# Down-projection weights issued by ScalarE instead of SyncE in a mixture-of-experts block

### Which function is being tuned?

```python
def moe_ffn(h, w_router, b_router, w_up, b_up, w_down, b_down):
    ...
    def expert_block(args):
        xb, e = args
        u = xb @ w_up[e] + b_up[e]
        glu = jnp.minimum(u[:, :D_FF], SWIGLU_LIMIT)
        lin = jnp.clip(u[:, D_FF:], -SWIGLU_LIMIT, SWIGLU_LIMIT)
        act = glu * jax.nn.sigmoid(SWIGLU_ALPHA * glu) * (lin + 1.0)
        return act @ w_down[e] + b_down[e]
    ...
    y = y_pad.reshape(cap, D)[dest] * gate[order][:, None].astype(t.dtype)
    return jax.ops.segment_sum(y, tok, num_segments=N).reshape(B, S, D)
```

### Which lines change?

SyncE's list of chunks keeps its numbering and leaves out the down chunks of runs 1 to 30. ScalarE issues them in its own hardware queue: four after the gates of a run, ahead of the copy of the next run's rows. It reads the expert's number from the same list and waits on the same counter. Its loop is written out, so that the run's number is a constant.

```diff
@@ -572,6 +572,8 @@
                 for c in range(UP_CHUNKS if up else DOWN_CHUNKS):
                     n = issued[0]
                     issued[0] += 1
+                    if 2 * PER_EXPERT <= n < MAIN - DOWN_CHUNKS and not up:
+                        continue
                     if n >= MOE_RING:
                         sp_.wait_ge(chunk_used, n - MOE_RING + 1)
@@ -1467,11 +1469,19 @@
+            def load_down(r):
+                e = a.value_load(order_i[0:1, r.n:r.n + 1], min_val=0, max_val=NE - 1)
+                for c in range(DOWN_CHUNKS):
+                    a.wait_ge(chunk_used, r.times(PER_EXPERT, 2 * UP_CHUNKS + c) - MOE_RING + 1)
+                    s = slot_of(r, 2 * UP_CHUNKS + c)
+                    a.dma_start(moe_slot[s], down_chunk(e, c)).then_inc(chunk_in[s], 16)
+
             def iteration(r, more=True):
                 results(r + -1, r + -1, 2 * UP_CHUNKS)
                 hidden_out_A(r)
                 gates(r + 1)
                 if more:
+                    load_down(r + 1)
                     rows_out_A(r + 2)
@@ -1479,13 +1489,10 @@
             gates(Run(1))
+            a.wait_ge(lists_ready, 1)
+            load_down(Run(1))
             rows_out_A(Run(2))
-            for n in range(1, LOOP_FROM):
-                iteration(Run(n))
-            with a.Fori(0, LOOP_TURNS) as turn:
-                for u in range(3):
-                    iteration(Run(LOOP_FROM + u, turn))
-            for n in range(LOOP_TO, LAST - 1):
+            for n in range(1, LAST - 1):
                 iteration(Run(n))
```

### What does the profiler show before the change?

One profiled execution on the slowest core, in us unless ns is written; L12 is line 12 of the kernel. 1 busy time (PEld: TensorE's weight loads), 2 busy tenths in 40 slices (PEclk: granted clock), 3 DMA queues, 4 the chain that ended last, 5 costly groups with the idle time before them and its releaser, 6 DMA issues.

```text
span 1547.5 us, 27496 instructions
## 1 busy us (share of the span) xinstructions
PE 1486.3 (96%) x10874; PEld 617.6 (40%) x10874; DVE 505.4 (33%) x1340; ACT 247.3 (16%) x556; POOL 174.9 (11%) x191
## 2 busy tenths in 40 slices
PE   9999999999999999998999999999999999999997
PEld 5444476545544444322333242333333334333332
DVE  3224345331124544313332232322223222242223
ACT  3023433311112110101010011010001100011002
POOL 1000000070000002010101111011110111101110
PEclk9999999999999999999999999999999999999999
DMA  6311041053144989999999999999999999999995
GB/s 249 109 54 55 1 163 55 1 177 115 60 158 164 356 340 406 410 407 410 409 415 407 405 403 408 416 409 410 410 405 417 411 413 414 404 416 413 409 409 211
DMA packets 87350, 468.36 MB, mean 303 GB/s; under 512 B 12174, under 2 KB 12274, under 8 KB 37984
## 3 DMA queue, kind: packets, MB, share of 16 engines
q1 hardware_dynamic: 76056, 443.73, 70.6%
q0 software_dynamic: 11104, 22.93, 5.6%
q10 hardware_dynamic: 72, 0.02, 0.0%
HBM read 454.46 MB, written 16.91 MB: 305 GB/s over the span
## 4 chain that ended last, share of the span: by engine, by line
PE 49%; SPq 30%; DMA 16%; issue 2%; DVE 2%; ACT 0%; DVEq 0%; POOL 0%; POOLq 0%; ACTq 0%
SPq L588 29%; PE banks L850 25%; PE banks L910 8%; DMA arena<-in_w_down 6%; PE banks L967 4%; DMA ring<-in_w_up 4%; PE banks L934 3%; DMA ring<-in_w_down 2%; DMA x_res<-in_w_up 2%; DMA arena<-in_w_up 2%; PE banks L977 1%; PE banks L1148 1%; PE banks L1131 1%; PE banks L1060 1%; PE banks L1018 1%
## 5 line engine op out<-in xcount | busy, mean ns | idle before, releaser
L850 PE MATMUL banks<-ring,actT 128*128 128x512 f32 x448 | 198.6, 594 | 1.0 <-DVEq L468 1.0
L910 PE MATMUL banks<-arena 128*32 128x512 f32 x1544 | 173.2, 594 | 3.8 <-DMA arena<-in_w_up 3.8
L1872 DVE TENSOR_SCALAR tokA<-banks 64x512 f32<-64x512 f32 x64 | 43.7, 683 | 380.6 <-PE banks L910 373.5
L910 PE MATMUL banks<-ring,arena 128*32 128x512 f32 x1344 | 149.2, 593 | 1.6 <-DMA ring<-in_w_up 1.6
L736 POOL DMA_INDIRECT arena<-h_rows,arena x31 | 32.9, 1062 | 818.6 <-DVE arena L1843 794.2
L850 PEld LDWEIGHTS banks<-ring,actT 128*128 128x128 f32 x448 | 83.0, 191 | 93.8 <-issue 91.4
L1447 ACT ACTIVATE tokA<-tokA 128x512 f32<-128x512 f32 x32 | 20.2, 631 | 482.4 <-DVE tokA L1872 482.4
L967 PE MATMUL banks<-ring,arena 128*32 128x512 f32 x768 | 93.3, 593 | 3.4 <-DMA ring<-in_w_down 3.3
L934 PE MATMUL banks<-ring,arena 128*32 128x512 f32 x656 | 82.5, 604 | 10.9 <-DMA ring<-in_w_up 10.9
L967 PE MATMUL banks<-arena 128*32 128x512 f32 x736 | 90.0, 593 | 2.7 <-DMA arena<-in_w_down 2.6
L910 PEld LDWEIGHTS banks<-arena 128*32 128x32 f32 x1544 | 47.9, 110 | 110.5 <-issue 100.1
(11 more groups left out here) (377 smaller groups left out, 1683.9 us busy)
## 6 DMA issues: line engine op xcount, KB each, us to landing
arena<-in_w_up SPq DMA_DIRECT2D x98, 1024.0 KB
ring<-in_w_up SPq DMA_DIRECT2D x96, 1024.0 KB
ring<-in_w_down SPq DMA_DIRECT2D x48, 1024.0 KB
arena<-in_w_down SPq DMA_DIRECT2D x46, 1024.0 KB
x_res<-in_w_up SPq DMA_DIRECT2D x32, 1024.0 KB
actT<-in_w_up SPq DMA_DIRECT2D x30, 1024.0 KB
actT<-in_w_down SPq DMA_DIRECT2D x18, 1024.0 KB
x_res<-in_w_down SPq DMA_DIRECT2D x16, 1024.0 KB
```

Of the source, the lines that this page charges most:

```text
L850: mm = pe.matmul(o, lhsT, rhs, start=(k == 0), stop=(k == KT - 1))
L910: mm = pe.matmul(bank[g][32 * t:32 * t + 32, :], lhsT, w[:, 512 * t:512 * t + 512], start=False, stop=(k == KT - 1))
L1872: v.tensor_scalar(gluA[64 * g:64 * g + 64, :], bank[g][0:64, :], LIMIT, None, ALU.min).then_inc(gluA_ready, 1)
```

### How fast was the old version?

| what | value |
|---|---|
| measured, median of 3 runs | 1551.17 us (1551.02 to 1554.05) |
| profiled execution, own time | 1549.31 us |
| its span | 1547.5 us |
| PE busy | 1486.3 us, 96% |
| DVE, ACT, POOL busy | 505.4, 247.3, 174.9 us |
| DMA, mean over the span | 303 GB/s, 468.36 MB |
| chain that ended last | PE 49%, SPq 30%, DMA 16% |

### What was predicted before the run?

From 560 us on transfers bound the kernel, with TensorE only some 4% behind. Issue work and late requests on a shared wire together cost 0.5 us a run net: 30 x 0.5 = 15 us, 1551 + 15 = 1566 us, range 1546 to 1600 us.

### What happened to the run time?

Slower: a run takes 1.1% more time than it did.

The kernel is slower: 1568.46 us (1566.83 to 1569.92) against 1551.04 us, ratio 1.0109 with a 95% interval of [1.0098, 1.012]. The profiled execution took 1567.37 us, its span is 1565.6 us, 18.1 us more than before. The bytes are the same (468.37 against 468.36 MB).

A forecast was written before the change was run, and what follows sets the result against it.

The forecast's parts named there:

- the wire bounds the stream: Expert weight stream from 560 us on: DMA engines busy 1.02 at 410 and 411 GB/s; same bytes, so the floor stays.
- the rival: Expert weight stream: two queues lift 410 to about 420 GB/s, saving 22 us, ending at 1529 us; chance of faster 0.17.
- ScalarE's issue time: Between a run's gates and the next rows' copy: four issues take 7 us, costing about 4 us over three runs.
- late requests and a wire shared with up weights that are wanted sooner: Down weights requested some 14 us after slots came free; in wide stretches engines may run dry 1 to 2 us a run.
- the issue term: ScalarE's four issues before the next rows' copy: about 7 us, costing TensorE about 4 us over three runs.

The follow-up runs named there:

- run 1: A run inside the kernel, not a follow-up kernel; after the change its four down chunks were asked for 11 us late.
- run 6: A run inside the kernel, not a follow-up kernel; its copy of hidden rows stands at 714.95 in the kernel before.
- run 22: A narrow run inside the kernel, not a follow-up kernel; its copy of hidden rows stands at 1240.49 in the kernel before.
- run 25: A narrow run inside the kernel, not a follow-up kernel; its copy of hidden rows stands at 1337.26 in the kernel before.
- run 31: A narrow run inside the kernel, not a follow-up kernel; its copy of hidden rows stands at 1521.73 in the kernel before.

### Why the time was forecast well and the reasons were not

The forecast was 1566 us and 1568.46 us was measured. The direction and the size held; of the terms behind them one was wrong outright, and the other was of the right kind but counted in the wrong way. That the size came out is luck. The main cause of the loss, 10.5 of 17.4 us, is that down chunks in a second queue arrive ahead of up chunks that TensorE wants sooner.

**Right: the wire bounds the stream and two queues do not widen it.** It was said that the transfers set the floor of the expert phase and that this floor stays. From 900 to 1500 us the kernel moved 410 and 411 GB/s before and 409 and 410 after, with the DMA engines (the wire) busy 1.02 of the time in both; the rival, 1529 us by a rate of 420 GB/s, did not come. The Trainium skill, "DMA: Bandwidth & Descriptors", section "Issuing engines are not separate DMA queues", says that all issuers share the same 16 engines and that a second issuer saves only issue time; the trace agrees with its 409 and 410 GB/s.

**Wrong: ScalarE's issue time.** It was said that four issues take about 7 us, by SyncE's 1.97 us for one, and make TensorE wait 4 us in three runs for its rows. An issue took 0.34 us, also directly behind another; four with what lies between held the copy back by 1.96 us in a wide run, where the rows were ready 4.5 us before TensorE wanted them, and over all runs TensorE's weight loads waited for them once, for 1.0 us. SyncE's own issues of up chunks fell from 1.99 to 0.33 us once its queue held fewer chunks. A duration that was most likely a wait for room was read as a price of work. The term is zero within 1.6 us: with ScalarE issuing for runs 6 to 20 the kernel took 1551.5 us, the time of the kernel before (ratio 1.0 [0.999, 1.001]), which also clears the written-out loop.

**Right in kind, wrong in form: late requests and a wire shared with up weights that are wanted sooner.** Together with the issue term they were put at 0.5 us a run, with no sum behind that figure. It is no cost a run. Two separate amounts make up the 17.4 us.

The first, about 7 us, is lost once. At the start no requests are waiting in the queues, and run 1's down chunks were asked for after its gates, at 571.6 us, instead of from 560.2 us on. SyncE's up chunks alone did not fill the time: from 562 to 573 us the wire moved 40 GB/s instead of 390. With the requests of all runs ahead of the gates, still by ScalarE, it moved 395 GB/s there and the kernel took 1561.36 us; with SyncE issuing for runs 1 to 5 it took 1561.47 us, 10.5 us above the kernel before. The forecast had the DMA engines run dry in the wide runs, 1 to 2 us each; in the trace they were busy 1.02 of the time there.

The second, about 10.5 us, is the main one, and it is a matter of order. In one queue the chunks land about as TensorE wants them. With two, down chunks take their share of the wire at once and pass up chunks that are wanted sooner. After the change TensorE waited for no down chunk at all, but up to 4.7 us for an up chunk. What lies ready too early is by estimate the four down chunks of a run, 1 MB each at 410 GB/s, 4 x 2.56 = 10.2 us of wire; by the copies of the hidden rows TensorE ran 4.9 to 9.7 us late with ScalarE issuing for runs 6 to 20 and 8.4 to 11.2 us late with runs 25 to 30. The wire stays full, so nothing is lost yet; TensorE just runs behind it. At the end of the stream this debt of order must be paid. In both kernels TensorE takes the down-projections of the last two runs after the last up-projection. Before, that up-projection had its last chunk some time ahead of the end of the stream, and the down chunks landed while TensorE computed; after, down chunks land first and the last up chunk near the end, and both down-projections still lie ahead of TensorE. Together with the loss of the start, the last up-projection ended 18.7 us later than before, and from there both kernels take the same time (37.2 and 37.8 us). That the debt is due only at the end is shown by a pair of kernels: ScalarE issuing for runs 6 to 20 alone cost 0.0 us, issuing for runs 25 to 30 alone cost 10.9 us. After a return to one queue TensorE catches up: in the first of these it was 6.3 us late at run 6, still 3.8 us at run 22 and level at run 25. The lower clock is not the main cause: over the span the mean granted clock was 0.994 in the kernel that lost 10.9 us and 0.991 in the one that lost nothing.

That 15 us were forecast and 17.4 us measured is therefore luck and no proof of the sum: part of it was put on an engine that cost nothing, and all of it was spread over thirty runs, while the loss is taken at the start and at the end.

The Trainium skill, "DMA: Bandwidth & Descriptors", section "Queues, rings and completion order", says that each DMA engine goes round the queues that have work for it, a packet from one, then a packet from the next. The trace agrees: with both queues loaded, from 1505 to 1520 us, SyncE's moved 2.87 MB and ScalarE's 2.88 MB.

### What carries over to other kernels?

Where one queue delivers chunks in the order of their use and the wire is the bound, a second queue changes the order and not the rate: ask which chunk lands last before the tail, since a debt of order cost nothing inside this stream and all of it at the end. When requests move behind another engine's work, look first at the start, where no backlog hides the delay. An issue that takes long in a trace may be waiting for something; the shortest one of the same shape is nearer to its price.

### What did the runs show of the hardware that was not expected?

SyncE's issue of a 1 MB transfer lasted 1.99 us (median, up chunks into the arena, 900 to 1000 us) with all chunks in its queue, and 0.33 us with two thirds of them.

Some waits of TensorE cost more than their length, as its clock fell with them: over 640 to 650 us the granted clock was 0.83, a mix of its two levels, 2.4 and 1.2 GHz. Two groups of 16 matmuls on TensorE's timeline of the kernel after, ahead of the wait and behind it:

```profile
639.29 1.92 PE L912 MATMUL banks<-ring,arena 128*32 128x512 f32 x16 [0.57 <-DMA ring<-in_w_up]
645.24 3.37 PE L912 MATMUL banks<-arena 128*32 128x512 f32 x16 [4.03 <-DMA arena<-in_w_up]
```

After a wait of 4.03 us the group took 3.37 us instead of 1.92. The last up chunk of run 31 met the same (3.48 us after 2.76 us of waiting, with a granted clock of 0.54 from 1525.2 to 1528.4 us), so about 1.6 us of the loss at the end is the clock's. The length of the wait alone does not decide it: a group at 677.30 us took 1.92 us after 3.81 us of waiting.
